# A hybrid decoder layer on 8 cores: the means of squares of the convolution and attention outputs formed by TensorE products over all chunks, without GpSimd's halving sums

### Which function is being tuned?

```python
xn = rms_norm(x, norm_mix); mem_n = rms_norm(mem, norm_mem)
q_a, k_a, v_a, c_h, c_b, c_c, q_m = split(xn @ w_in)
attn_out = sliding_window_attention(...)          # (S, 512), 8 heads of 64
conv_out = c_b * (conv_w3(c_c * c_h) + conv_b)    # (S, 256)
mem_out  = memory_cross_attention(...)            # (S, 256)
merged = concat([rms_norm(attn_out, g_a), rms_norm(conv_out, g_c), rms_norm(mem_out, g_m)])
x = x + merged @ w_out
x = x + (silu(xn2 @ w_gate) * (xn2 @ w_up)) @ w_down,  xn2 = rms_norm(x, norm_ffn)
# rms_norm(x, g) = x * rsqrt(mean(x*x, axis=-1) + 1e-6) * g
```

### Which lines change?

GpSimd's `fold` and its semaphore are gone. TensorE's `mean_squares` waits for ScalarE's squares (`mix_squared`) in every case, and makes one product for each chunk and tile, added in the bank: `("conv", (4, 5))` and `("attn0"/"attn1", (0, 1, 2, 3))`. The constants are the same.

```diff
                 def mean_squares(name, chunks, mean, tiles):
-                    if name in FOLDED:
-                        pe.wait_ge(s.mix_folded, FOLDED.index(name) + 1)
-                    else:
-                        pe.wait_ge(s.mix_squared, mix(name))
+                    pe.wait_ge(s.mix_squared, mix(name))
...
-                mean_squares("conv", (4,), MEAN_C, range(T))
+                mean_squares("conv", (4, 5), MEAN_C, range(T))
...
-                mean_squares("attn0", (0,), MEAN_A, (0,))
+                mean_squares("attn0", (0, 1, 2, 3), MEAN_A, (0,))
                 turn_probs(9)
                 out_attn(0, 0)
-                mean_squares("attn1", (0,), MEAN_A, (1,))
+                mean_squares("attn1", (0, 1, 2, 3), MEAN_A, (1,))
...
-                def fold(name, first, n, toks):
-                    pool.wait_ge(s.mix_squared, mix(name))
-                    while n > 1:
-                        n //= 2
-                        low_half = m.msq[:, first:first + n, toks]
-                        done = pool.tensor_tensor(low_half, low_half, m.msq[:, first + n:first + 2 * n, toks], ALU.add)
-                        if n > 1:
-                            steps.then_wait(done)
-                    done.then_inc(s.mix_folded, 1)
...
-                fold("conv", 4, CC, slice(0, TOK))
                 refine("conv")
-                fold("attn0", 0, 4, own(0))
-                fold("attn1", 0, 4, own(1))
                 refine("attn0")
```

More of the change, by code:

```diff
@@ L273, in build @@
         s.max_ready, s.exp_ready, s.rcp_ready, s.probs_ready = sem("max_ready"), sem("exp_ready"), sem("rcp_ready"), sem("probs_ready")
-        s.mix_folded, s.conv_ready, s.convl_ready, s.mix_squared = sem("mix_folded"), sem("conv_ready"), sem("convl_ready"), sem("mix_squared")
+        s.conv_ready, s.convl_ready, s.mix_squared = sem("conv_ready"), sem("convl_ready"), sem("mix_squared")
         s.yh_ready, s.yl_ready, s.ydiag_ready, s.yB_ready = sem("yh_ready"), sem("yl_ready"), sem("ydiag_ready"), sem("yB_ready")
@@ L287, in build @@
         MIX = ["conv", "attn0", "attn1", "mem0", "mem1"]
-        FOLDED = MIX[:3]
         def root(name):
```

### Where does the old version spend its time?

How to read it: one execution, slowest core, us unless ns; L and a number is a source line. 1 busy time by engine, 2 the same in 40 slices (tenths; PEclk the granted TensorE clock), 3 DMA queues, 4 the chain that set the end, 5 groups by cost and what they waited for, 6 DMA issues and landing times.

```text
span 312.5 us, 4882 instructions; the slowest of 8 cores (310.2 to 312.5 us)
## 1 busy us (share of the span) xinstructions
PE 300.9 (96%) x1993; PEld 268.0 (86%) x1993; DVE 194.3 (62%) x248; ACT 169.5 (54%) x260; POOL 22.9 (7%) x67
## 2 busy tenths in 40 slices
PE   5699999999999999999999999999999999999995
PEld 4588888799666878999999989898989999898984
DVE  0594795789876868849555454638284655545443
ACT  1387787997989948657253353433433524335300
POOL 0001133020152030000000000000000000000000
PEclk9789999999999999999999999999999999999999
DMA  5999995324043370383837355454445463640003
GB/s 145 241 316 356 336 332 180 126 101 159 10 149 124 136 263 8 134 271 110 291 138 265 139 185 220 151 214 172 167 173 201 153 253 136 251 154 0 0 2 134
DMA packets 8950, 53.89 MB, mean 172 GB/s; under 512 B 1120, under 2 KB 1248, under 8 KB 3040
## 3 DMA queue, kind: packets, MB, share of 16 engines
q1 hardware_dynamic: 8928, 53.58, 49.4%
HBM read 52.52 MB, written 1.05 MB: 171 GB/s over the span
## 4 chain that ended last, share of the span: by engine, by line
PE 89%; DMA 3%; DVE 3%; ACT 2%; SPq 1%; POOL 1%; issue 1%; DVEq 0%
PE bank L154 28%; PE bank L155 27%; PE bank L156 27%; DMA x_then_y<-in_x 3%; PE bank L387 2%; PE bank L533 1%; PE bank L544 1%; POOL log_conv L162 1%; ACT probs L900 1%; PE bank L571 1%; PE bank L558 1%; DVE conv_sum L1231 1%; DVE probs L1188 1%; SPq L350 1%; DVE x_then_y L1269 0%
## 5 line engine op out<-in xcount | busy, mean ns | idle before, releaser
L1098 DVE TENSOR_TENSOR weights_low<-weights_raw,weights_high 128x2048 fp32r<-128x2048 f32 x44 | 100.7, 2291 | 39.7 <-ACT weights_high L784 39.7
L784 ACT ACTIVATE weights_high<-weights_raw 128x2048 fp32r<-128x2048 f32 x44 | 83.8, 1911 | 76.0 <-PE bank L156 76.0
L154 PE MATMUL bank<-y_high,weights_high 128*128 128x256 f32 x352 | 99.2, 282 | 0.0
L156 PE MATMUL bank<-y_high,weights_low 128*128 128x256 f32 x352 | 98.9, 281 | 0.0
L155 PE MATMUL bank<-y_low,weights_high 128*128 128x256 f32 x352 | 98.9, 281 | 0.0
L154 PEld LDWEIGHTS bank<-y_high,weights_high 128*128 128x128 f32 x352 | 66.3, 188 | 0.7 <-issue 0.3
L155 PEld LDWEIGHTS bank<-y_low,weights_high 128*128 128x128 f32 x352 | 66.3, 188 | 0.4
L156 PEld LDWEIGHTS bank<-y_high,weights_low 128*128 128x128 f32 x352 | 66.3, 188 | 0.0
L155 PE MATMUL bank<-weights_low,hid_high 128*128 128x512 f32 x88 | 34.8, 395 | 0.0
L156 PE MATMUL bank<-weights_high,hid_low 128*128 128x512 f32 x88 | 34.8, 395 | 0.0
L154 PE MATMUL bank<-weights_high,hid_high 128*128 128x512 f32 x88 | 34.8, 395 | 0.0
(11 more groups left out here) (203 smaller groups left out, 412.6 us busy)
## 6 DMA issues: line engine op xcount, KB each, us to landing
weights_raw<-in_pieces SPq DMA_DIRECT2D x45, 1024.0 KB, 6.0
mask<-in_masks SPq DMA_DIRECT2D x1, 1536.0 KB, 18.0
weights_raw<-in_pieces SPq DMA_DIRECT2D x4, 256.0 KB, 6.5
mem_rows<-in_mem SPq DMA_DIRECT2D x2, 512.0 KB, 17.6
out<-x_then_y SPq DMA_DIRECT2D x4, 256.0 KB, 2.3
x_then_y<-in_x SPq DMA_DIRECT2D x2, 256.0 KB, 6.0
x_then_y<-in_x SPq DMA_DIRECT2D x1, 512.0 KB, 10.2
halo_rows<-in_x SPq DMA_DIRECT2D x1, 512.0 KB, 13.6
```

Source lines behind the costliest of these rows:

```text
L154: pe.matmul(out, sh, mh, start=start, stop=False)
L156: return pe.matmul(out, sl, mh, start=False, stop=stop)
L784: act.activation(weights(m.wh, i), m.raw[:, i % RAW_SLOTS, :], ACT.Copy).then_inc(s.high_ready, 1)
L1098: dve.tensor_tensor(weights(m.wl, i), m.raw[:, i % RAW_SLOTS, :], weights(m.wh, i), ALU.subtract).then_inc(s.low_ready, 1)
```

### How fast was the old version?

| | us |
|---|---|
| median of 3 runs | 314.73 (313.89 to 315.25) |
| the profiled execution, its own time | 314.56 |
| its span, first to last instruction, slowest core (core 1) | 312.5 (cores: 310.2 to 312.5) |
| TensorE busy in it | 300.9 (96%) |
| VectorE, ScalarE, GpSimd busy | 194.3, 169.5, 22.9 |

### What did the forecast say?

TensorE, busy 300.9 of 312.5 us, was taken as the bound. Attention's 12 x 0.1125 = +1.35 us, with 0 from the convolution and GpSimd's folds, gave 314.73 + 1.35 = 316.08, say 316.0 us; range 314.8 to 317.0.

### Faster or slower?

New time over old: 1.0042, so close to no change.

The changed kernel takes 316.22 us (median of 15 runs, 315.19 us the fastest) against 314.76 us (15 runs, 313.89 us the fastest) of the kernel before. The ratio is 1.0042, 95% interval 1.0024 to 1.0060: slower by 0.4%, and inside the 0.5% that counts as the same. Forecast were 316.0 us, 314.8 to 317.0, and a ratio of 1.004. (In both sets a few executions in which a whole die ran at a lower clock, 340 us and more, are left out of the ratio; the medians count them.)

The account below looks back on a forecast made before the run.

Parts of the forecast that it names:

- The price of a product: On TensorE, each f32 mean product is two records of 0.1125 us, so it costs 0.225 us.
- the bounds of 0.064 and 0.271: Prices per record either side of 0.1125 us: loads of half as many columns below, the longest record duration above.
- Attention pays all of it: Both attention tiles' means on full TensorE: 12 added records at 0.1125, +1.35 us, with no wait removed.
- The convolution costs and brings nothing on TensorE: At the convolution's mean, four added records and the removed fold wait bring 0, as ScalarE's exponentials hold TensorE until 87.31.
- VectorE's mean 0.28 earlier: VectorE gets the convolution's mean at 85.58 instead of 85.86, so `low(9)` and `low(10)` start 0.28 us earlier.
- The root of the convolution no earlier, the first operation of GpSimd the long one: GpSimd's four root operations all run behind `low(10)`, ending at 91.14 against 91.15; gain -0.01 us or 0.
- Nothing behind gives it back: After attention, the only gap, 0.5 us for VectorE's addition at 118.45, stays; TensorE is full from then on.
- cheap products: Rival: one-column products hide their weight load, 0.064 us per record; with the 0.27 gain +0.50, 315.2 us; chance 0.07.
- non-overlapping records: Rival: additions into one column each wait for the one before, up to 0.271 us each; +3.25, 318.0 us; chance 0.05.
- the late means as a brake on `low(11)`: Rival: attention tile 0's late mean delays VectorE's `low(11)`, needed by `out_attn(0, 1)`; decides only over 3.1 us late; chance 0.02.
- the gain from the convolution's wait: Rival: removing the convolution's wait gives TensorE 0.27 us at 91.99 and some 0.1 at `out_conv(0, 0)`; 315.7 us; faster 0.03.

Follow-up runs that it names:

- e2: Kernel before with only the two attention means formed by products over four chunks, the convolution keeping GpSimd's fold; ratio 1.0044 to the kernel before.
- e3: Changed kernel with each attention product made twice and the constant halved; ratio 1.0099 to the kernel before.
- e6: Changed kernel with squares and constants in fp32r and two equal moving columns, one record per product; ratio 0.9982 to the kernel before.
- e1: Kernel before with only the convolution's mean formed by products over both chunks, attention keeping GpSimd's folds; ratio 1.0003 to the kernel before.
- e4: Kernel before with the convolution's mean by products, each made twice with half the constant, attention keeping folds; ratio 1.0010 to the kernel before.
- e5: Kernel before with VectorE's `low(10)` moved behind the convolution's first add; ratio 1.0001 to the kernel before, stage -0.27 us.
- e8: Kernel before with four unused products of ones (8 records) put between `turn_probs(4)` and `turn_probs(5)`; ratio 0.9987 to the kernel before.

### Why was the prediction right?

By its own steps:

- *The price of a product*, 0.225 us, two loads of 0.1125: measured 0.111 to 0.112 a record from 2 to 16 records (e2, e3), and one record where there is one load (e6). The choice of the row of the same instruction over the bounds of 0.064 and 0.271 was the step on which the number hung.
- *Attention pays all of it*: 12 records, +1.33 alone (e2), +1.32 in the whole, forecast +1.35. The 0.02 too much is the rounding of the pace.
- *The convolution costs and brings nothing on TensorE*: shown (e1). One step in it failed. I had TensorE run from the turned probabilities into the wait for ScalarE's exponentials and expected that wait to grow from 0.5 to about 0.8. It stayed at 0.53. TensorE is stopped earlier, in the middle: `turn_probs(5)` waits for `scale_probs(5)` on ScalarE (0.33 us, L904). There are two waits for ScalarE one behind the other, and the time fell into the first. It made no difference to the sum: the scores start 3.73 or 3.74 us behind the squares' start with 4 records at the mean (before, e6), with 8 (changed, e1) and with 16 (e4). So e1's zero is not a cost and a gain that happen to cancel on TensorE.
- *VectorE's mean 0.28 earlier*: 0.27 (85.39 + 0.20 against 85.86).
- *The root of the convolution no earlier, the first operation of GpSimd the long one*: exactly so, `out_conv(0, 1)` at the same distance from the squares within 0.01. It was a matter of 0.07 us which of the two came first, a margin too narrow to count on. e5 shows what lay on the other side: 0.27.
- *Nothing behind gives it back*: the wait at the turning of y is 0.51 in every kernel, and TensorE is busy in 160.00 of 160 us from 140 on. e3's 3.11 went through to the end too: behind the turning of y its cores take 194.3 to 194.7 us like the others (the ratio makes 3.12 us, but its interval reaches from 2.1 to 4.1).

Of the rivals, cheap products fell by e3, non-overlapping records by e3, the late means as a brake on `low(11)` by e3, which made that mean 1.57 us late against the kernel before and still paid only for its records (`low(11)` started 1.1 us late there and in the changed kernel 0.2; the 3.1 at which it would have decided was not reached), and the gain from the convolution's wait by e1.

### What carries over to other kernels?

On an engine that is full, price an added instruction by the distance between starts of its like in the trace, and count records, not calls; an idle engine's work that nobody waits for is no saving when it moves to the full one. Where an added piece falls into a gap, look not only whether it fits but who reads its result: in e4 the records fitted and the late result cost 0.61 us. And to compare kernels by less than a per cent, take a stage between two fixed instructions on every core of one profile; it told 0.05 us here, where fifteen runs told 0.6. Look behind the stage as well, since it says nothing of what is given back there.

### What I had not expected

**The clock fell in the hole, on a few cores.** In e1 on cores 5 and 6, in e2 on 6 and 7 and in e3 on 6, the stage is 1.19 us longer than on their neighbours, which is nearly the size of the whole change. Core 5 of e1, in four stretches of 2 us:

```profile
84.00:86.00 2.00, 1.91 (x16) 1.59 (x15) 1.89 (x7) 2.00 (x7) 0.00 (x0) 1.00 0.00 0
86.00:88.00 2.00, 1.48 (x10) 1.22 (x10) 2.00 (x4) 1.97 (x9) 0.34 (x1) 0.78 0.00 0
88.00:90.00 2.00, 2.00 (x7) 1.15 (x6) 1.94 (x2) 2.00 (x6) 1.92 (x2) 0.50 0.00 0
90.00:92.00 2.00, 2.00 (x11) 1.62 (x11) 0.68 (x1) 0.77 (x2) 0.58 (x3) 0.86 0.92 328
```

The figure behind GpSimd's (the one ahead of the DMA share) is the granted clock: 1.00, 0.78, 0.50, 0.86. It fell to the lower level, 1.2 GHz, for some 3.5 us, and by these shares it fell within half a microsecond of the start of the scores, which stand behind a wait of 0.5 us: in all five cases the scores, eight records, take 1.67 to 1.95 us instead of 1.13, and products behind them start 0.43 us apart instead of 0.23. It came in 5 of the 24 cores' records of e1 to e3 and in none of the 56 others (before, changed, e4 to e8). Whether the idle time brings it, the runs don't show. Of the kernels that keep the wait ahead of the scores, 5 of 64 records have a fall; of the two without it, e4 and e8, none of 16 has, which at that rate says little. Nor is the kernel told apart from the chip here: e1 to e4 ran on one chip, e5 to e8 on another. It adds to the scatter of the medians, as the time is that of the slowest core.

**The only listed wait for GpSimd was worth little.** GpSimd's 0.9 us addition ahead of the convolution's mean made the longest wait in the list and looked like the thing to remove. Replaced by four records on TensorE it brings 0.00 us in the stage (e1); taken away with the number of records kept it brings 0.17 (e6), and that by way of an earlier root, not by the 0.7 us of the wait itself.
